# Hybrid attention and state-space encoder layer: scores of both heads in one product over zero-padded q, accumulators evicted bank by bank, and work moved between the stages

## Chip, cores and metric

One Trainium2 chip; the program runs on 8 of its cores. The time is that of the device, in microseconds, of the slowest core; the time of a kernel is the median of its runs.

## The reference, cut to what matters

One encoder layer is applied to a prompt of 16384 tokens and four samples of 4096, of width 1024, conditioned on a vector c.

```
mod = silu(c) @ W_ada + b_ada            # 6 x 1024: shift, scale, gate, twice
h   = RMSNorm(x) * (1 + scale1) + shift1
q, k, v, u = split(h @ W_in)             # 4 x 512
attn = dilated centred windows, 8 heads x 64, rotary q and k,
       (window, dilation) = (128, 1), (512, 4), (2048, 16), merged by their denominators
ssm  = S5 in both directions on u (32 groups x 16 channels, 64 complex states), then GLU
x = x + gate1 * ([RMSNorm(attn) | RMSNorm(ssm)] @ W_o)
h = RMSNorm(x) * (1 + scale2) + shift2
x = x + gate2 * ((silu(h @ W1) * (h @ W3)) @ W2)
y = RMSNorm(x)
```

## The kernel before, in words

Each core owns 4096 tokens and computes 1024 more on either side for the attention windows; for the state-space part it also projects the u of 12288 other tokens. The program has stages, with a barrier over the five engines after each (`stage_end`, line 137). Inside a stage each engine has a function of its own that issues its instructions in a fixed order written out by hand; semaphores tie them. SyncE (SP) and GpSimd (POOL) issue most of the DMAs, ScalarE (ACT) a few.

Stage 0 (`sp_0`, `dve_0`, `act_0`) loads 15 small constants on ScalarE's queue, streams 8 pieces of w_ada and 8 of w_in of 1 MB through the ring `wring`, makes the modulation of the first norm and the scaled bf16 weights `win_b`.

Stage A projects 36 tiles of 512 tokens: 24 of other tokens (u alone), 8 own ones (q, k, v, u) and 4 of the halo. During the own tiles the other four blocks of the modulation are made on the side: POOL loads 32 pieces `wst` of w_ada (`pool_a_wld`), ScalarE scales each by a value of silu(c) (`act_a_mod`), POOL adds them up (`pool_a_mod`) and stores the sums to `accd`. POOL's queue also carries the stores of q, k and v, ScalarE's the projections' evictions.

Stage C1 (`sp_c1`, `pool_c1`, `pe_c1`, `act_c1`, `dve_c1`) runs 32 pairs of products for the chunk states of the scan: SyncE loads VD, Xs, the pieces `Uc` of u and, in one DMA of 6 MB, the table `Wl`; POOL makes `Dm`, TensorE `ps_e` and `ps_g`, VectorE the sums with `Wl` (line 1300). At its end 32 products (line 1264, 64 records) turn `accd` into modulation columns.

Stage B is the attention. Four pairs of heads p; in each, 48 groups: units d16 of four groups (dilation 16) first, then units d14 of eight (four of dilation 1, four of dilation 4). A group has 1024 score columns: three blocks of keys for each of two heads. `pe_b` computes the scores of group n (line 1057, six products with 64 rows, one head on the upper and one on the lower half), then the products with v of group n - 2 (line 1074) into `acc_ps` (four PSUM banks). ScalarE exponentiates (line 1086), VectorE multiplies by the mask into `pTm` (line 1112) and runs one step of the scan over 128 chunks (`dve_c2_step`, four operations of 128x64). At the end of a unit the accumulator is emptied: for d16 VectorE copies head 0 (line 1122) and ScalarE head 1 to `acc16`; for d14 VectorE adds `acc16` and head 0 into `accsb` (line 1131), ScalarE copies head 1, VectorE adds again, and `accsb` is stored. POOL issues 44 DMAs that cast w1 and w3 to bf16 (line 1039).

```
1064: un = 8 * p + (u if kind == "d16" else 4 + u)
1071: if gi == 0 and un > 0:
1072:     e.wait_ge(s_evA if h == 0 else s_evB, un)
```

Stage C3 makes the state-space output and stores it to `g_s`. Stage E loops over 8 tiles of 512 tokens: gate, norms, W_o, FFN (lines 1759 and 1782). It begins with the four loads of `gt` from `g_s` (`sp_e_gt`, line 1646); `pool_e` issues the loads of the second residual tile and of w2 at the same time.

## Time and profile before

| | us |
|---|---|
| median of 3 runs | 2697.68 (2694.98 to 2914.4) |
| profiled execution, its own time | 2703.75 |
| its span, slowest core (core 5) | 2702.2 |
| shortest span of a core (core 1) | 2613.0 |
| stage 0, to the first projection of A | 0 to 121 |
| own tiles of stage A | 440 to 718 |
| stage C1 | 799 to 937 |
| stage B, barrier to the first product with v, and the rest | 937 to 975, 975 to 1371 |
| stage C3 | 1371 to 1520 |
| stage E, start to the first FFN product, and the rest | 1520 to 1620, 1620 to 2702 |

Over the whole span TensorE is busy 2185.1 us (81%), VectorE 1263.5 (47%), ScalarE 1120.6 (41%) and POOL 743.0 (27%). A share over the whole span mixes stages with different limits, so the profile is read by stage: which engine is full there, and what ends the idle time of the engine that is to be full. "Granted clock" is TensorE's, 1.00 being 2.4 GHz and 0.50 being 1.2.

### The profile page before, as it was taken

The page shows a single profiled execution, that of the slowest core. Times are in us where ns is not written, and L with a number is a line of the kernel's source. Part 1 is how long each engine was busy: PE and PEld are TensorE (multiplying, and loading weights), DVE is VectorE, ACT ScalarE, POOL GpSimd, SP SyncE. Part 2 cuts the span into 40 slices and gives each one's busy share as a digit, 9 for nine tenths or more (in the row PEclk, how much of TensorE's full clock was granted, in tenths as well). Part 3 has the DMA queues.
Part 4 walks back from the last instruction along what each step waited for, and adds up shares of the span by engine and source line. Part 5 has one row for each costly group of instructions (what it writes and reads, how often), then busy time and mean ns, then how long its engine had stood idle before and what let it go on. Part 6 is the DMA issues. An engine that isn't in the chain of part 4 may idle for free.

```text
span 2702.2 us, 39200 instructions; the slowest of 8 cores (2613.0 to 2702.2 us)
## 1 busy us (share of the span) xinstructions
PE 2185.1 (81%) x12254; PEld 1084.6 (40%) x12254; DVE 1263.5 (47%) x2497; ACT 1120.6 (41%) x1432; POOL 743.0 (27%) x771
## 2 busy tenths in 40 slices
PE   0399978888955847777848359999999999999997
PEld 0255534443422424444425214444444444444443
DVE  4533337666753748777546234242424242424221
ACT  2276754443413435556655133343434343434321
POOL 2166933344514602000015121121212121212101
PEclk9999998999987857578669769999999999999998
DMA  6689886888879599841465734363636364535150
GB/s 184 214 284 300 283 265 151 173 184 165 162 85 280 149 208 110 156 121 25 88 180 136 174 76 128 91 192 89 191 90 192 89 191 90 190 91 179 56 164 32
DMA packets 233159, 419.49 MB, mean 155 GB/s; under 512 B 94656, under 2 KB 138720, under 8 KB 222848
## 3 DMA queue, kind: packets, MB, share of 16 engines
q1 hardware_dynamic: 161872, 313.66, 40.5%
q0 software_dynamic: 70352, 103.10, 19.4%
q8 instruction: 106, 1.74, 0.3%
q14 instruction: 93, 0.76, 0.1%
q10 hardware_dynamic: 736, 0.23, 0.0%
HBM read 354.31 MB, written 92.18 MB: 165 GB/s over the span
## 4 chain that ended last, share of the span: by engine, by line
PE 57%; DMA 17%; DVE 8%; issue 7%; ACT 4%; SPq 4%; POOL 2%; ACTq 0%; DVEq 0%; POOLq 0%
PE ps_h L1759 22%; PE ps_h L1782 11%; PE pj_ps L733 5%; DMA Us<-uo 5%; PE ps_fr L1739 4%; PE ps_acc L1074 4%; PE ps_s L1057 3%; DMA wst<-w_ada 3%; DMA g_s<-ysb 3%; PE pj_ps L730 2%; DMA gt<-g_s 2%; PE ps_g L1258 1%; DMA vd<-v_s 1%; SPq L1209 1%; DMA v_s<-vo 1%
## 5 line engine op out<-in xcount | busy, mean ns | idle before, releaser
L1759 PE MATMUL ps_h<-h2T,w 128*128 128x512 bf16 x2816 | 623.1, 381 | 7.2 <-ACT h2T L1860 4.6
L1685 POOL TENSOR_TENSOR sacc<-sacc,sqr 128x512 f32<-128x512 f32 x160 | 202.6, 1266 | 845.4 <-ACT sqr L1801 836.8
L1759 PEld LDWEIGHTS ps_h<-h2T,w 128*128 128x128 bf16 x2816 | 275.7, 98 | 352.7 <-issue 27.5
L1976 DVE TENSOR_TENSOR actT<-ps_h,silu 128x512 bf16<-128x512 f32 x176 | 121.7, 691 | 409.5 <-PE ps_h L1759 273.3
L1782 PE MATMUL ps_h<-actT,w_b 128*128 128x512 bf16 x1408 | 305.2, 380 | 0.0
L1086 ACT ACTIVATE pT<-ps_s 128x1024 bf16<-128x1024 f32 x192 | 196.7, 1026 | 204.6 <-PE ps_s L1057 186.2
L1074 PE MATMUL ps_acc<-pTm,vd 128*65 128x128 bf16 (+1 forms) x1280 | 191.6, 320 | 110.3 <-DVE acc L1122 44.6
L1879 ACT ACTIVATE silu<-ps_h 128x512 f32<-128x512 f32 x176 | 104.8, 595 | 377.1 <-PE ps_h L1759 350.2
L733 PE MATMUL pj_ps<-xn,win_b 128*128 128x512 bf16 x1088 | 250.5, 381 | 0.7 <-DVE vo L900 0.7
L1074 PEld LDWEIGHTS ps_acc<-pTm,vd 128*65 128x65 bf16 x1280 | 131.7, 151 | 190.4 <-issue 186.9
L1782 PEld LDWEIGHTS ps_h<-actT,w_b 128*128 128x128 bf16 x1408 | 137.7, 98 | 166.2
L1112 DVE TENSOR_TENSOR pTm<-pT,maskT 128x1024 bf16<-128x1024 bf16 x192 | 132.5, 690 | 110.5 <-ACT pT L1086 110.1
L733 PEld LDWEIGHTS pj_ps<-xn,win_b 128*128 128x128 bf16 x1088 | 106.0, 98 | 131.7 <-issue 12.4
L1057 PE MATMUL ps_s<-qT,kT 64*128 64x128 bf16 (+1 forms) x1152 | 142.9, 365 | 13.8 <-DMA qT<-qT_s 13.5
L1801 ACT ACTIVATE sqr<-xq 128x512 f32<-128x512 f32 x112 | 68.0, 626 | 203.6 <-DVE xq L1998 195.0
L1998 DVE SCALAR_TENSOR_TENSOR xq<-ps_h,modc,xq 128x512 f32<-128x512 f32 x64 | 48.1, 751 | 222.3 <-PE ps_h L1782 222.3
L864 DVE TENSOR_TENSOR utm<-pj_ps,rsb 128x512 f32<-128x512 f32 x96 | 65.6, 692 | 154.9 <-ACT uo L785 79.9
L733 PE MATMUL pj_ps<-xb,win_b 128*128 128x512 bf16 x576 | 134.0, 385 | 0.0
L763 ACT ACTIVATE xb<-xt 128x2048 bf16<-128x2048 f32 x60 | 113.5, 1899 | 27.9 <-DVEq L139 17.3
L1300 DVE SCALAR_TENSOR_TENSOR junkc<-ps_g,Wl 128x256 f32<-128x256 f32 x192 | 68.6, 421 | 75.3 <-DMA Wl<-W_s 54.5
L730 PE MATMUL pj_ps<-win_b,xn 128*128 128x512 bf16 x384 | 97.3, 410 | 1.6 <-DVE t L886 1.6
L785 ACT ACTIVATE uo<-utm,qkub 128x512 bf16<-128x512 f32 x96 | 65.9, 712 | 65.3 <-DMA Us<-uo 41.3
(227 smaller groups left out, 3117.1 us busy)
## 6 DMA issues: line engine op xcount, KB each, us to landing
xt<-xothT SPq DMA_DIRECT2D x24, 2048.0 KB, 12.0
w<-w1b SPq DMA_DIRECT2D x176, 256.0 KB, 3.2
w<-w3b SPq DMA_DIRECT2D x176, 256.0 KB, 4.0
xt<-xaT SPq DMA_DIRECT2D x12, 2048.0 KB, 14.7
wst<-w_ada POOLq DMA_DIRECT2D x32, 512.0 KB, 7.4
Uc<-Us SPq DMA_DIRECT2D x64, 256.0 KB, 4.4
xq<-xres POOLq DMA_DIRECT2D x8, 2048.0 KB, 10.7
y_out<-xq POOLq DMA_DIRECT2D x32, 512.0 KB, 5.5
```

Source lines behind the costliest of these rows:

```text
L730: i = e.matmul(out=pj_ps[n % 4][:], lhsT=xn[b][:, kc, cc * 128:(cc + 1) * 128], rhs=win_b[:, kc, 1024:1536], start=(kc == 0), stop=(kc == 7))
L733: i = e.matmul(out=pj_ps[n % 4][:], lhsT=win_b[:, kc, col0:col0 + 128], rhs=x_b(ti)[:, kc, :] if is_oth[ti] else xn[b][:, kc, :], start=(k ...
L763: e.activation(out=x_b(ti)[:, ks, :], in_=xt[ti % 2][:, ks, :], func=AF.Copy).then_inc(s_xc, 1)
L1057: i = e.matmul(out=s_ps[n % 2][:, h, c0:c0 + w], lhsT=kT[p % 2][64 * h:64 * h + 64, sl(kbase, 128, d)], rhs=qT[p % 2][64 * h:64 * h + 64, ...
L1074: i = e.matmul(out=o_ap, lhsT=varr[d][p % 2][:, chunk, r, 65 * h:65 * h + 65], rhs=pTm[m % 3][:, h, cols_], start=(h, bank) not in started ...
L1086: e.activation(out=pT[n % 3][:], in_=s_ps[n % 2][:], func=AF.Exp, scale=0.125).then_inc(s_ex, 1)
L1112: e.tensor_tensor(out=pTm[n % 3][:], in0=pT[n % 3][:], in1=maskT[:].unsqueeze(1).to_broadcast([128, 2, 512]), op=ALU.mult).then_inc(s_pm, 1)
L1685: e.tensor_tensor(out=sacc[i % 2][:], in0=sacc[i % 2][:], in1=sqr[g % 2][:], op=ALU.add).then_inc(s_add, 1)
L1739: i = e.matmul(out=fr_bank("W", tt, fc)[:], lhsT=wo[:, kc, fc * 128:(fc + 1) * 128], rhs=rhs, start=(kc == 0), stop=(kc == 7))
L1759: i = e.matmul(out=h_bank(tt, 2 * j + wi)[:], lhsT=w13[k % NW][:, wi, kc, :], rhs=h2T[:, kc, :], start=(kc == 0), stop=(kc == 7))
L1782: i = e.matmul(out=h_bank(tt, 44 + fc)[:], lhsT=w2_b[:, j, fc * 128:(fc + 1) * 128], rhs=actT[:, j, :], start=(j == 0), stop=(j == NFC - 1))
L1976: e.tensor_tensor(out=actT[:, j, :], in0=h_bank(tt, 2 * j + 1)[:], in1=silu[k % 2][:], op=ALU.mult).then_inc(s_act, 1)
```

## The change

In stage 0 SyncE waits for the 15 small loads after its first ring load. The four later blocks of the modulation move from stages A and C1 into B: `waT`, transposed on the host, comes in 32 loads on ScalarE's queue, VectorE multiplies each by silu(c) on all partitions and sums along the row. The casts of w1 and w3 are spread over A (14) and B (30). At the end of A SyncE loads VD, Xs and three `Uc`; `Wl` comes in four chunks; k, q and v of the first pair are loaded in C1. In B q lies in a tile with two halves, each head on its own rows and zeros in the other's (set by POOL), so that three products with all 128 rows give the scores of both heads; exponentials and mask work in place on `pT`, the mask being stored twice as wide; the scan moves to POOL (`pool_c2`); d16 accumulators are emptied one bank after every second group, d14 ones by VectorE's additions into `acc16`, bank 0 after the last group and bank 1 one group later; stores go from `acc16`. In C3 three of the four `gt` loads of the first tile are issued after waits for the stores of `g_s`; the fourth stays at the start of E, where POOL waits for `gt` before its loads, and VectorE's first two steps change places. Tiles are placed anew in SBUF for this.

```diff
+    w_ada = din("w_ada", [D, 2 * D])
+    waT = din("waT", [32, 128, 1024])
...
                 e.dma_start(out=wring[n % 6][:], in_=src).then_inc(s_wr[n % 6], 16)
+                if n == 0:
+                    e.wait_ge(s_ld0, 240)
...
+            e.wait_ge(s_us, 512)
...
+                        e.dma_start(out=VD[64 * comp:64 * comp + 64, c2, j2, :, :].rearrange("p q k -> p (q k)"),
+                                    in_=P8_s.ap()[64 * j2:64 * j2 + 64, a_ * 288:(a_ + 1) * 288]).then_inc(s_vd, 16)
...
+                for j2 in range(2):
+                    e.dma_start(out=Xs[64 * comp:64 * comp + 64, j2, :, :].rearrange("p q x -> p (q x)"),
+                                in_=Xb_s.ap()[64 * j2:64 * j2 + 64, comp * 4096:(comp + 1) * 4096]).then_inc(s_vd, 16)
+            for qq in range(3):
+                sp_uc(e, qq)
+            e.wait_ge(s_vd, 192)
+            for qq in range(3):
+                e.wait_ge(s_uc[qq], 64)
...
-        def pool_a_wld(e, n):
-            cb, kc = divmod(n, 8)
-            e.dma_start(out=wst[n % 2][:], in_=w_ada.ap()[kc * 128:(kc + 1) * 128, 2048 + cb * 1024:3072 + cb * 1024]).then_inc(
-                s_wal[n % 2], 16)
...
-                e.tensor_tensor(out=accw[:], in0=accw[:], in1=wst[n % 2][:], op=ALU.add).then_inc(s_pa, 1)
...
-            e.activation(out=accw[:] if kc == 0 else wst[n % 2][:], in_=wst[n % 2][:], func=AF.Copy,
-                         scale=silu_c[:, kc:kc + 1]).then_inc(s_am, 1)
+        def pool_cast(e, n):
+            if n and n % 10 == 0:
+                e.wait_ge(s_wffn, 16 * n)
+            wsrc, wdst, j = (w1, w1b, n // 2) if n % 2 == 0 else (w3, w3b, n // 2)
+            e.dma_start(out=wdst.ap()[j], in_=wsrc.ap()[:, j * 128:(j + 1) * 128].rearrange(
+                "(kc p) f -> p kc f", p=128)).then_inc(s_wffn, 16)
 
...
+                if is_own[ti] and t < 9:
+                    for q in range(2):
+                        pool_cast(e, 2 * (ti - NOTH) + q)
...
+            e.dma_start(out=mDc[:], in_=consts.ap()[:, 1280:1344]).then_inc(s_mD, 16)
+            e.wait_ge(s_mD, 16)
...
-                if is_own[ti] and k % 2 == 1:
-                    act_a_mod(e, 4 * (ti - NOTH) + k // 2)
...
-                qT.append(sb(f"qT{i}", [128, SEG], BF16, pb))
+                qT.append(sb(f"qT{i}", [128, 2, SEG], BF16, pb))
...
-            maskT = sb("maskT", [128, 512], BF16, pb)
-            pT = [sb(f"pT{i}", [128, 2, 512], BF16, pb) for i in range(3)]
-            pTm = [sb(f"pTm{i}", [128, 2, 512], BF16, pb) for i in range(3)]
+            maskT = sb("maskT", [128, 1024], BF16, pb)
...
-            accsb = [sb(f"accsb{i}", [65, 2, 1024], F32, pb) for i in range(2)]
...
+            e.dma_start(out=kT[i][:], in_=kT_s.ap()[p * 128:(p + 1) * 128, :]).then_inc(s_kq[i], 16)
+            for h in range(2):
+                e.dma_start(out=qT[i][64 * h:64 * h + 64, h, :],
+                            in_=qT_s.ap()[p * 128 + 64 * h:p * 128 + 64 * h + 64, :]).then_inc(s_kq[i], 16)
...
+                    e.dma_start(out=srow[:], in_=bass.AP(cvec, 0, [[0, 128], [1, 1024]])).then_inc(s_srow, 16)
+                    sp_b_kq(e, 1)
+                    sp_b_v(e, 1)
...
+                    e.wait_ge(s_evA, 2 * (8 * p + 4 + u + 1))
+                    e.wait_ge(s_evB, 2 * (8 * p + 4 + u + 1))
...
-                        e.dma_start(out=attn_s.ap()[2 * p + h, :, c0:c0 + 1024], in_=accsb[un % 2][0:64, h, :]).then_inc(s_ao[un % 2], 16)
+                        e.dma_start(out=attn_s.ap()[2 * p + h, :, c0:c0 + 1024], in_=acc16[0:64, h, c0:c0 + 1024]).then_inc(s_ao, 16)
...
+            e.memset(qT[1][64:128, 0, :], 0.0).then_inc(s_qz, 1)
+            e.wait_ge(s_qz, 3)
+            e.memset(qT[1][0:64, 1, :], 0.0).then_inc(s_qz, 1)
+            for o, c, w in ((0, 640, 128), (256, 768, 128), (512, 768, 256)):
+                e.dma_start(out=maskT[:, o:o + 2 * w].rearrange("p (h n) -> p h n", h=2),
+                            in_=bass.AP(consts, c, [[1344, 128], [0, 2], [1, w]])).then_inc(s_mask, 16)
+            e.wait_ge(s_qz, 4)
+            pool_c2(e)
...
-                    for ci, (c0, w, qb) in enumerate(((0, 128, 0), (128, 256, 0), (384, 128, 1))):
+                    for ci, (o0, w, qb) in enumerate(((0, 128, 0), (512, 256, 0), (256, 128, 1))):
                         kbase = r + HALO - 64 * d + 128 * d * (b0 + ci)
-                        for h in range(2):
-                            i = e.matmul(out=s_ps[n % 2][:, h, c0:c0 + w], lhsT=kT[p % 2][64 * h:64 * h + 64, sl(kbase, 128, d)],
-                                         rhs=qT[p % 2][64 * h:64 * h + 64, sl(qbase + 128 * d * qb, w, d)],
-                                         start=True, stop=True, skip_group_check=True)
+                        i = e.matmul(out=s_ps[n % 2][:, o0 // 512, o0 % 512:o0 % 512 + 2 * w].rearrange("p (h n) -> p h n", h=2),
+                                     lhsT=kT[p % 2][:, sl(kbase, 128, d)], rhs=qT[p % 2][:, :, sl(qbase + 128 * d * qb, w, d)],
+                                     start=True, stop=True, skip_group_check=True)
                     i.then_inc(s_sc, 1)
...
-                            e.wait_ge(s_evA if h == 0 else s_evB, un)
+                        if gi in (0, 2) and un > 0:
+                            e.wait_ge(s_evA if h == 0 else s_evB, 2 * un - 1 + gi // 2)
...
-                            i = e.matmul(out=o_ap, lhsT=varr[d][p % 2][:, chunk, r, 65 * h:65 * h + 65], rhs=pTm[m % 3][:, h, cols_],
+                            i = e.matmul(out=o_ap, lhsT=varr[d][p % 2][:, chunk, r, 65 * h:65 * h + 65], rhs=pT[m % 3][:, p_cols(h, cols_)],
...
+        def act_b_wat(e, n):
+            if n >= 2:
+                e.wait_ge(s_mw, n - 1)
+            e.dma_start(out=wat[n % 2][:], in_=waT.ap()[n]).then_inc(s_wal[n % 2], 16)
+
...
+            act_b_wat(e, 0)
+            act_b_wat(e, 1)
+            e.wait_ge(s_srow, 16)
+            e.activation(out=srow[:], in_=srow[:], func=AF.Silu).then_inc(s_srow, 1)
...
+                        e.wait_ge(s_pvB, n - 2)
+                    e.activation(out=pT[n % 3][:], in_=s_ps[n % 2][:].rearrange("p a n -> p (a n)"), func=AF.Exp, scale=0.125).then_inc(s_ex, 1)
+                    if n % 5 == 4 and n // 5 < 30:
+                        act_b_wat(e, n // 5 + 2)
...
-                    if gi == ng - 1:
+                    if kind == "d16" and gi % 2 == 1:
...
+                        if p and u == 0 and gi == 1:
+                            e.wait_ge(s_ao, 256 * p)
+                        ev16(e, e.activation, 1, u, gi // 2, func=AF.Copy).then_inc(s_evB, 1)
+
+        def ev16(e, op, h, u, bank, **kw):
+            r0 = 4 * u + 2 * bank
+            return op(out=acc16[:, h, :].rearrange("p (q r) -> p r q", r=16)[:, r0:r0 + 2, :],
+                      in_=acc_ps[0:65, h, bank * 512:(bank + 1) * 512].rearrange("p (r q) -> p r q", q=256), **kw)
+
+        def dve_b_ev14(e, p, u, bank):
+            c0 = u * 1024 + bank * 512
+            if u == 0 and bank == 0:
+                e.wait_ge(s_evA, 2 * (8 * p + 4))
+                e.wait_ge(s_evB, 2 * (8 * p + 4))
+            for h in range(2):
+                e.tensor_tensor(out=acc16[:, h, c0:c0 + 512], in0=acc_ps[0:65, h, bank * 512:(bank + 1) * 512],
+                                in1=acc16[:, h, c0:c0 + 512], op=ALU.add).then_inc(s_evA if h == 0 else s_evB, 1)
...
-                    e.tensor_tensor(out=pTm[n % 3][:], in0=pT[n % 3][:], in1=maskT[:].unsqueeze(1).to_broadcast([128, 2, 512]),
+                    e.tensor_tensor(out=pT[n % 3][:], in0=pT[n % 3][:], in1=maskT[:],
...
+                    if n % 5 == 2 and n // 5 < 32:
+                        k = n // 5
+                        if k == 0:
+                            e.wait_ge(s_srow, 17)
+                        e.wait_ge(s_wal[k % 2], 16 * (k // 2 + 1))
+                        e.scalar_tensor_tensor(out=wat[k % 2][:], in0=wat[k % 2][:], scalar=1.0, in1=srow[:], op0=ALU.mult,
+                                               op1=ALU.mult, accum_out=macc[:, k:k + 1]).then_inc(s_mw, 1)
+                if n > LOOK and seq[n - LOOK - 1][1][0] == "d14" and seq[n - LOOK - 1][1][2] == 7:
+                    dve_b_ev14(e, seq[n - LOOK - 1][0], seq[n - LOOK - 1][1][1], 1)
...
+                    if kind == "d14" and gi == 7:
+                        e.wait_ge(s_pvB, m + 1)
+                        dve_b_ev14(e, p, u, 0)
+            dve_b_ev14(e, 3, 3, 1)
+            e.wait_ge(s_mw, 32)
+            e.tensor_tensor(out=modc[:, 16:48], in0=macc[:], in1=cols[:, C_BADA + 16:C_BADA + 48],
+                            op=ALU.add).then_inc(s_dv0, 1)
...
+            for w in range(4):
+                for dr in range(2):
+                    qs = slice(16 * dr + 4 * w, 16 * dr + 4 * w + 4)
+                    e.dma_start(out=Wl[:, :, qs, :], in_=W_s.ap()[:, :, qs, :]).then_inc(s_wl[w], 16)
...
+            for qq in range(3, 16):
+                e.wait_ge(s_g, 2 * (qq - 2))
+                sp_uc(e, qq)
+                if qq == 8:
+                    sp_b_kq(e, 0)
+                if qq == 10:
+                    sp_b_v(e, 0)
+            e.wait_ge(s_ld1, 48)
...
+            e.wait_ge(s_D, 64)
+            e.memset(qT[0][64:128, 0, :], 0.0).then_inc(s_qz, 1)
+            e.wait_ge(s_qz, 1)
+            e.memset(qT[0][0:64, 1, :], 0.0).then_inc(s_qz, 1)
...
-            e.wait_ge(s_ld1, 64)
-            for j in range(32):
-                i = e.matmul(out=mod_ps[:, j:j + 1], lhsT=acc1[:, j * 128:(j + 1) * 128], rhs=ones_f[:, 0:1],
-                             start=(j == 0), stop=(j == 31), skip_group_check=True)
...
+        def pool_c2(e):
...
+            for st in range(127):
...
+                if st % 4 == 3 and 14 + st // 4 < 44:
+                    pool_cast(e, 14 + st // 4)
+            own()
...
-                if 20 <= g < 20 + NW:
+                if 20 <= g < 24:
                     sp_e_w13(e, g - 20)
+                if g in (12, 20, 28):
+                    e.wait_ge(s_yst[0], 16 * (g - 4) // 2)
+                    e.wait_ge(s_yst[1], 16 * (g - 4) // 2)
+                    sp_e_gt(e, 0, g // 8 - 1)
...
-            sp_e_gt(e, 0)
+            sp_e_gt(e, 0, 3)
+            sp_e_w13(e, 4)
...
+            e.wait_ge(s_gt, 64)
             e.dma_start(out=xq[1][:], in_=xres.ap()[1]).then_inc(s_xq[1], 16)
...
+            dve_e_at(e, 0)
             dve_e_gb(e, 0)
-            dve_e_at(e, 0)
```

## Rows read from the trace of the kernel before

**Rows 1.** The chain of waits over the whole span: start us, us, what

```profile
10.15 24.91 DMA ones_f<-consts
143.24 3.45 PE pj_ps L733 x16
926.69 9.54 PE ps_mod L1264 x64
940.22 35.06 DMA vd<-v_s
1520.58 43.33 DMA gt<-g_s
```

**Rows 2.** By stretch: length, busy PE, PEld, DVE, ACT, POOL, clock, DMA, GB/s

```profile
440.00:718.00 278.00, 244.42 (x1220) 112.97 (x1219) 190.50 (x248) 120.30 (x144) 111.24 (x101) 0.94 0.81 168
799.00:937.00 138.00, 93.90 (x640) 45.60 (x640) 69.24 (x386) 49.38 (x96) 66.66 (x65) 0.82 0.69 204
975.00:1371.00 396.00, 307.48 (x2414) 181.04 (x2414) 276.72 (x732) 233.76 (x220) 28.33 (x33) 0.71 0.61 107
```

**Rows 3.** Waits between 440 and 718 us (own tiles): total us, times, longest

```profile
ACT wst L643 <- DMA wst<-w_ada: 38.9, 7, 8.2
PE sw_ps L707 <- ACT qraw L803: 32.5, 8, 7.3
```

**Rows 4.** Busy time by stretch, stage C1 in two parts

```profile
799.00:860.00 61.00, 21.00 (x118) 7.86 (x120) 12.84 (x72) 11.66 (x22) 21.11 (x21) 0.67 0.91 273
860.00:927.00 67.00, 63.69 (x466) 28.62 (x461) 53.86 (x300) 37.32 (x74) 45.56 (x44) 0.98 0.58 172
```

**Rows 5.** Waits over the whole span

```profile
PE ps_acc L1074 <- DVE acc L1122: 44.6, 16, 3.7
PE ps_acc L1074 <- DVE accsb L1131: 42.5, 15, 3.9
```

**Rows 6.** DMA issues: count, KB each, median us to landing

```profile
Uc<-Us SPq DMA_DIRECT2D x64, 256.0 KB, 4.4
Wl<-W_s SPq DMA_DIRECT2D x1, 6144.0 KB, 29.2
```

**Rows 7.** Timeline of PE in stage B: start us, us, operation, count, idle before

```profile
1054.44 0.63 PE L1074 MATMUL ps_acc<-pTm,vd 128*65 128x128 bf16 x6
1056.56 0.63 PE L1057 MATMUL ps_s<-qT,kT 64*128 64x128 bf16 x6
1057.12 1.06 PE L1074 MATMUL ps_acc<-pTm,vd 128*65 128x128 bf16 x8
1058.12 0.40 PE L1057 MATMUL ps_s<-qT,kT 64*128 64x128 bf16 x6
1058.44 1.06 PE L1074 MATMUL ps_acc<-pTm,vd 128*65 128x128 bf16 x8
1065.10 1.04 PE L1074 MATMUL ps_acc<-pTm,vd 128*65 128x128 bf16 x6 [3.88 <-DVE accsb L1131]
...
1086.30 1.14 PE L1057 MATMUL ps_s<-qT,kT 64*128 64x128 bf16 x6
1087.37 1.06 PE L1074 MATMUL ps_acc<-pTm,vd 128*65 128x128 bf16 x6
```

**Rows 8.** Groups of instructions in stage B: busy us, mean ns, idle before

```profile
L1086 ACT ACTIVATE pT<-ps_s 128x1024 bf16<-128x1024 f32 x189 | 193.7, 1026 | 180.6 <-PE ps_s L1057 162.2 <-DVE pTm L1112 17.1
```

**Rows 9.** Groups of POOL, and its timeline in stage A

```profile
L1039 POOL DMA_DIRECT2D w3b<-w x22 | 18.9, 1323 | 40.7 <-issue 17.8 <-DMA w1b<-w 14.3 <-DMA w3b<-w 8.7
...
128.14 0.30 POOL L552 TENSOR_TENSOR wB<-Wt,Asq 128x64 f32<-128x64 f32 x1
128.58 0.32 POOL L552 TENSOR_TENSOR Wt<-wA,wB 128x64 f32<-128x64 f32 x1
```

**Rows 10.** Busy time by stretch, stage B at dilation 1 and 16

```profile
1058.00:1061.00 3.00, 2.98 (x34) 2.10 (x34) 2.58 (x11) 2.40 (x3) 0.00 (x0) 1.00 1.47 243
1085.90:1089.00 3.10, 3.10 (x20) 1.53 (x20) 1.90 (x8) 2.06 (x3) 1.56 (x2) 0.50 1.36 147
```

More of the change, by code:

```diff
@@ L447, in build @@
         s_wal = [sem(f"s_wal{i}") for i in range(2)]
-        s_am = sem("s_am")
-        s_pa = sem("s_pa")
-        s_acd = sem("s_acd")
+        s_mw = sem("s_mw")
+        s_mD = sem("s_mD")
+        s_vd = sem("s_vd")
+        s_uc = [sem(f"s_uc{i}") for i in range(3)]
+        s_srow = sem("s_srow")
         N_TAB = 128
@@ L493, in build @@
             ud = sb("ud", [128, 4, 8, 512], BF16, pa2)
-            wst = [sb(f"wst{i}", [128, 1024], F32, pa2) for i in range(2)]
-            accw = sb("accw", [128, 1024], F32, pa2)
         pa.close()
@@ L527, in sp_a_cs, with sp_uc @@
             e.dma_start(out=cs_t[b][:, 1, :], in_=sinT.ap()[:, t * TA:(t + 1) * TA]).then_inc(s_cs[b], 16)
+        def sp_uc(e, qq):
+            for sg_ in range(4):
+                e.dma_start(out=Uc[qq % 3][:, sg_, :, :], in_=Us.ap()[sg_, 2 * qq:2 * qq + 2].rearrange(
+                    "g p n -> p g n")).then_inc(s_uc[qq % 3], 16)
         def sp_a(e):
@@ L930, in build @@
         s_evB = sem("s_evB")
-        s_addB = sem("s_addB")
-        s_ao = [sem(f"s_ao{i}") for i in range(2)]
+        s_ao = sem("s_ao")
+        s_qz = sem("s_qz")
         psc = ExitStack()
@@ L1008, in sp_b @@
                 if p == 0:
-                    for i in range(2):
-                        e.dma_start(out=kT[i][:], in_=kT_s.ap()[i * 128:(i + 1) * 128, :]).then_inc(s_kq[i], 16)
-                        e.dma_start(out=qT[i][:], in_=qT_s.ap()[i * 128:(i + 1) * 128, :]).then_inc(s_kq[i], 16)
-                        sp_b_v(e, i)
+                    e.dma_start(out=srow[:], in_=bass.AP(cvec, 0, [[0, 128], [1, 1024]])).then_inc(s_srow, 16)
+                    sp_b_kq(e, 1)
+                    sp_b_v(e, 1)
                 for u in range(4):
@@ L1571, in build @@
             actT = sb("actT", [128, NFC, 512], BF16, pp_)
+            w13 = [sb("w13e", [128, 2, 8, 128], BF16, pp_)]
+            gt = sb("gt", [128, 4, 512], F32, pp_)
             wo = sb("wo", [128, 8, D], BF16, pp_)
@@ L1574, in build @@
             xq[0] = sb("xq0", [128, 8, 512], F32, pp_)
-            w13 = [sb(f"w13{i}", [128, 2, 8, 128], BF16, pp_) for i in range(NW)]
+            w13 = [sb(f"w13{i}", [128, 2, 8, 128], BF16, pp_) for i in range(NW - 1)] + w13
             fr_ps = [ps(f"ps_fr{i}", [128, 512], F32, pp_) for i in range(2)]
@@ L1640, in h_bank, with sp_e_gt @@
             return h_ps[(52 * tt + u) % 6]
-        def sp_e_gt(e, tt):
+        def sp_e_gt(e, tt, cc0=None):
             if tt:
                 e.wait_ge(s_sn, 4 * tt)
-            for cc in range(4):
+            for cc in range(4) if cc0 is None else [cc0]:
                 e.dma_start(out=gt[:, cc, :].rearrange("p (s n) -> p s n", s=8), in_=bass.AP(
```

202 lines of the change are left out of this document (62 added, 140 removed).

## The prediction

> **What bounds the kernel now.** I read the cores first, then the busy time in stretches cut at the stage boundaries, then the chain of waits inside each stretch. The slowest core's span is 2702.2 us and the profiled execution took 2703.75, some 6 above the median of the three runs (2697.68); the sum below is made against 2703.75 and the 6 is taken off at the end. From 1620 us on the FFN keeps TensorE busy, and the diff leaves it alone; everything it touches lies before. The reader should see four kinds of loss there. First, waits for loads at stage starts: the small constants of stage 0 land only after 24.9 us, stage B starts behind 35.1 us of loads, stage E behind 43.3 us for `gt` [rows 1]. Second, in the own tiles of stage A TensorE is busy 244 of 278 us [rows 2]; the rest is waits that lead back over ScalarE's queue to the loads of `wst` [rows 3]. Third, stage C1 spends its first 61 us at 273 GB/s with TensorE busy for 21, and the other 67 us with TensorE busy for 63.7 [rows 4], then 9.5 us of modulation products [rows 1]. Fourth, in stage B TensorE is busy 307 of 396 us [rows 2], and nearly all that is missing are two waits for the eviction of the accumulators, 44.6 and 42.5 us [rows 5].
>
> **Part by part.** *Stage 0.* SyncE waits for the 15 small loads after the first ring load. They land about 5 us after their start, as four `Uc` pieces of 256 KB do [rows 6], and not 24.9: -20. Bounds: 0, if the ring loads held back are then late themselves, and -21.
>
> *Stage A, own tiles.* The 32 loads of `w_ada`, the 32 scalings and the 28 additions leave. TensorE's 33.6 us of idle time [rows 2] go nearly whole, since the load waits of `wst` alone are 38.9 us of ScalarE's time, and TensorE's wait behind ScalarE's queue 32.5 [rows 3]; a faster clock after fewer pauses (0.94 granted now) gives some 6 more: -40. Bounds: -20, if the 14 casts that POOL's queue gets here and the stores share the old fate, and -44. At the end of the stage 15 loads and a wait on them are added on queues that are done: +4 (0 to +15), since the stores of `v_s` run there anyway.
>
> *Stage C1.* The products for `mod` go (9.5, rows 1). The 12 loads of VD and Xs and three `Uc` are there already, so the 61 us with 21 busy [rows 4] shrink to the time of one `Wl` quarter. What is late next: DMA has 13 x 1 MB `Uc`, 6.3 MB `Wl` [rows 6] and 6.5 MB of stage B's first q, k, v, together 26.4 MB, which at 273 GB/s [rows 4] take 97 us; TensorE needs about 67 + 8 at full clock. I take 102 for 138: -36. Bounds -47 (TensorE at its own pace) and -23 (230 GB/s).
>
> *Stage B, start.* 38.6 us from the barrier to the first product with v, 35.1 of it one load [rows 1]. That load is now made in C1; left are the broadcast of `cvec`, a SiLU, the first exponential with its table and the mask: by the 1.03 of an exponential [rows 8] and loads of 4 to 5 us as `Uc`'s [rows 6] about 12, so -26 (-18 to -31).
>
> *Stage B, scores.* Now six K=64 products, the two heads on the two halves of the rows, stream 512 columns on each half side by side. In a group of dilation 16 they take 1.07 us from their start to the first PV product (1086.30 to 1087.37), 0.56 at dilation 4 (1056.56 to 1057.12), 0.32 at dilation 1 (1058.12 to 1058.44) [rows 7]. TensorE's ordinary K=128 products take 3.45 us for 16 x 512 columns, 2.37 columns a ns [rows 1]; so 0.32 holds 0.21 of stream and 0.11 of change-over. I take as much for the way back from PV to scores, 0.22 together. Merged, the 1024 columns stream one after the other: +0.94 (d 16), +0.45 (d 4) and +0.21 (d 1) in 64 groups each; that all products then use all rows saves the two change-overs, -0.22 in each of the 192. Per group +0.72, +0.23, -0.01: +60 us. Nothing in the trace shows a strided K=128 stream. From above: the change-overs stay, +102. From below: the strided columns cost as in the pair, because two streams read in turn through one port; then only d 1 grows, 64 x 0.21 - 42 = -29. I take +60, as the row for K=128 is the nearest.
>
> The Trainium skill, "TensorE: Matmul & The Clock Gate", Part 3: Packing small matmuls, says that small products on distinct row groups run at the same time in one array and that this is the gain of packing, which speaks against merging. By it the sum is the +60 to +102 above, and six products with 1024 columns in 0.32 us, more than one stream of 2.37 columns a ns could carry, agree.
>
> *Stage B, evictions.* 16 units of d 16 and 16 of d 1 and 4 cost TensorE 87 us, 2.2 to 3.9 each (3.88 in the row at 1065.10) [rows 5, 7]. Bank by bank, the d 16 evictions lie behind two further groups of over 2 us: nothing is left. After a d14 unit the next unit's first PV waits for two additions over half the width; half of 2.8 less the scores put ahead of it, 1.0 each: 16. So -71. VectorE also loses the scan (127 steps) and gets 32 multiply-sums; ScalarE keeps an exponential of 1.026 [rows 8] in groups of 1.3 or more, so neither becomes the bound. +60 - 71 = -11 for the main part, 385 instead of 396. Bounds -100 and +31; the clock is a rival (below).
>
> *POOL in stage B* gets the scan: two independent and two dependent operations, then the next step. By 128x64 operations in stage 0 to A (0.30 long; 0.44 to the start of a dependent one) [rows 9] a step is 0.30 + 3 x 0.44 = 1.62, 127 of them 206, with 30 casts at 1.32 each 40 [rows 9], the input stage some 17, start and waits of casts some 40: about 300, hidden by 385.
>
> *C3 and E.* C3 gets four w13 loads it had and three `gt` loads behind waits for stores in SyncE's queue: +3 (0 to +10). At the start of E one `gt` load instead of four, ahead of POOL's 2 MB and 5.6 MB loads: from 43.3 [rows 1] to some 4.4 as a 256 KB `Uc` piece [rows 6], at most a quarter, 10.8. -39, and -1 for the order of VectorE's first steps: -40 (-30 to -44). What is late next is the attention row's load.
>
> Sum: -20 - 40 + 4 - 36 - 26 - 11 + 3 - 40 = -166. 2703.75 - 166 = 2538; minus 6 for the median: **2532**.
>
> **Rivals.** *R1, the merged product streams strided columns as the pair did.* Then scores are -29, not +60: 89 less, of which the chain exponential, mask, PV takes some back; about 2532 - 70 = 2462. For: strides of 32 and 8 bytes already slow the stream (1.07 and 0.56 against 0.32), so the limit is in reading, not in the array. Against: d 1 streams at the array's own rate. Chance 0.10.
>
> *R2, stage B's clock falls.* Units of d 1 and 4 run partly at a granted 1.00, d 16 at 0.50 though TensorE was busy without a pause [rows 10]. If the former stay at 1.2 GHz, d 1 scores of 1024 columns take 0.43 more, and a PV of d 1, 0.63 long at 1054.44, takes the 1.06 of the slow d 16 group at 1087.37 [rows 7]: 64 x 0.86 = 55, of which slow units before already had perhaps a third: 2532 + 37 = 2569. Chance 0.15.
>
> *R4, DMA takes back half.* The own tiles are at 0.81 of DMA share, the first part of C1 at 0.91 [rows 2, 4]; casts and refills queue: half of -40 and of -36 return, 2570. Chance 0.13.
>
> *R3, slower than before: the scan on POOL becomes stage B's end.* POOL's steps would run beside VectorE's masks, whose operands both lie in SBUF. At 99 + 127 s us it is hidden up to s = 2.25 us a step, and the total passes that of before when it is 166 longer, at s = 3.56; at 3.7 B's main part is 569 long and the time is about 2716. Against: the row gives 1.62 [rows 9], and it would have to more than double. Chance 0.03.
>
> The Trainium skill, "GPSIMD Engine Reference", Key points, states that GpSimd shares its SBUF interfaces with VectorE and contends with instructions of two SBUF inputs; by it R3 would not be idle talk, though no run here shows the scan beside the masks.
>
> *The change doesn't do what it says*: the evictions' waits stay, for example because the mask in place ties exponential, mask and PV into one ring of three tiles. 87 - 16 = 71 return: 2603. Chance 0.04.
>
> **How the numbers follow.** The likeliest, with terms as taken and their small bounds, has 0.55: 2532, its own range 2503 to 2562. R1, R2, R4, R3 and the failed edit hold the other 0.45. The range 2455 to 2595 leaves out R3, most of the failed edit and half of R1's low side, under 0.2. Faster by over 2% means below 2643; all but R3 and mixtures of failures lie there: 0.94 faster, 0.03 within 2%, 0.03 slower. Some 2% is about what a measurement of this kernel can tell from no change.
>
> **What would show it.** Right: pitch of the own tiles near 33 us with no wait on `wst`; C1 near 102 with DMA at 250 GB/s or more; in B scores of d 16 about 1.9 us, no gap between scores and PV, waits on evictions near 16 in all; POOL done before 350 us of B; E's first FFN product 40 us sooner after the barrier. Wrong: d 16 scores near 1.0 (R1), granted clock 0.5 through B (R2), DMA waits in the own tiles or in C1 (R4), a barrier wait for POOL at the end of B (R3).

## The result, and the profile after

The changed kernel takes 2583 us (median of four runs, 2576 to 2592); against runs of the kernel before on the same chips the ratio is 0.958, 95% interval 0.952 to 0.964. It is faster by 4.2%, where 2532, or 6.1%, was forecast. That is above the 2503 to 2562 of the likeliest case and inside the whole range of 2455 to 2595.

The cores of the profiled execution first: the slowest and the fastest.

```profile
core 0: 2590.5 us, clock 0.918
core 2: 2543.4 us, clock 0.924
```

They lie 47 us apart, and in the profile before 89. Part of that spread is made in the stretch of the other tiles, up to the first own `ud`, where the change does nothing: 294 to 321 us by core here, 301 to 319 before. So stages, not spans, are compared: on each core a stage is cut where the first or last instruction of one name stands in the trace, and the means over the eight cores are worked out from these. "Again" is the same kernel on a second chip (a run below).

| stretch | before | after | again | forecast of the change |
|---|---|---|---|---|
| start to first `gr_ps` | 120.8 | 104.9 | 104.4 | -20 |
| to first own `ud` (other tiles) | 309.2 | 309.2 | 304.0 | 0 |
| own tiles, to last `ud` | 264.1 | 233.1 | 231.1 | -40 |
| end of A, to first `ps_e` | 102.3 | 113.7 | 103.1 | +4 |
| C1, first `ps_e` to last `ps_g` | 102.6 | 113.8 | 112.3 | -36 |
| last `ps_g` to first PV of B | 45.6 | 28.1 | 28.1 | -26 |
| B, first to last PV | 396.8 | 382.2 | 382.1 | -11 |
| to last `ysb` of C3 | 133.0 | 136.7 | 137.5 | +3 |
| to first `ps_h` of E | 96.4 | 56.2 | 56.1 | -40 |
| to the end | 1086.3 | 1085.2 | 1085.5 | 0 |
| sum of the lengths | 2657 | 2563 | 2544 | -166 |

The time follows the slowest core, which lay 45 us above the mean before and 27 here. The forecast's C1 ran from barrier to barrier and so holds part of the two stretches beside it; in this table only the three together can be set against it. They were to give back 58 us. They cost 5 in the first profile and gave 7 in the second. Every other row is within 9 us of its forecast. Cut at the barriers as the forecast was, that is where the next stage issues its first load, the three terms stand by themselves (means over the eight cores):

| stretch | before | after | again | forecast of the change (bounds) |
|---|---|---|---|---|
| end of A, last `ud` to the barrier | 82.8 | 111.3 | 100.8 | +4 (0 to +15) |
| C1, barrier to barrier | 132.7 | 119.3 | 117.8 | -36 (-47 to -23) |
| barrier to first PV of B | 34.9 | 25.0 | 24.9 | -26 (-18 to -31) |

Each of the three lies outside its own bounds: the end of A grew by 18 to 29 us, C1 gave 13 to 15, the start of B 10.

Busy time by stretch on core 0: length, then busy us and instructions of PE, PEld, DVE, ACT, POOL, then granted clock, DMA share, GB/s. The first three lines answer to [rows 2].

```profile
425.00:664.00 239.00, 232.93 (x1218) 110.86 (x1217) 168.51 (x246) 92.19 (x116) 47.05 (x60) 0.99 1.36 140
782.00:902.00 120.00, 87.85 (x576) 35.70 (x576) 66.44 (x371) 49.22 (x96) 71.94 (x65) 0.84 0.77 223
931.00:1315.00 384.00, 350.15 (x1847) 203.51 (x1847) 242.86 (x348) 221.85 (x221) 271.60 (x549) 0.78 0.63 133
```

The own tiles are now all TensorE: 232.9 of 239 busy, 0.99 granted. On six of the eight cores the stretch is 231 to 232 long, and in the second profile 231 on all eight, so it stands at its floor. In B TensorE is busy 350 of 384 us where it was 307 of 396: 43 us more of busy time in a shorter stretch. The DMA share of this view can pass 1, as it does here. C1 is what moved too little: 32 us of its 120 have TensorE idle. What it waited for there, and at the start of B (us in total, times, longest):

```profile
DVE junkc L1320 <- DMA Wl<-W_s: 49.9, 1, 49.9
...
PE ps_g L1282 <- DMA Uc<-Us: 25.7, 3, 11.0
DVE pT L1137 <- DMA maskT<-consts: 25.4, 1, 25.4
...
ACT L1099 <- DMA srow<-cvec: 10.1, 1, 10.1
```

The 49.9 of VectorE begin in the stage before and end 1.7 us after the first `Gx` that it could have used, so they cost little; the 25.7 of TensorE are three stops for pieces `Uc`, and the mask is the last thing that the first group of B waits for. The chain of waits from the end of A to B says where both come from (start us, us, what):

```profile
702.03 28.01 DMA v_s<-vo
...
745.56 26.42 DMA v_s<-vo
772.61 5.20 DMA mDc<-consts
...
805.07 9.45 DMA Uc<-Us
...
853.71 10.51 SPq L1004
867.26 7.84 DMA Uc<-Us
...
913.50 16.51 DMA maskT<-consts
```

These two stores of v take 26 to 28 us, while the loads put at the end of A are under way; the median of the 16 stores at the end of A is 22.5 us here (664 to 782 us) and was 11.9 before (718 to 821 us, core 5). In C1 SyncE's queue spends 10.5 us in issuing one load of v for the first pair (line 1004), and the next `Uc` comes behind it. The mask is 16.5 us on its way, among the loads of the second pair.

Stage B on TensorE, timeline of core 0, at dilation 16 and at dilation 1, to be held against [rows 7]:

```profile
1031.38 2.04 PE L1067 MATMUL ps_s<-qT,kT 128*128 128x256 bf16 x3
1033.24 1.03 PE L1084 MATMUL ps_acc<-pT,vd 128*65 128x128 bf16 x6
1034.07 2.03 PE L1067 MATMUL ps_s<-qT,kT 128*128 128x256 bf16 x3
...
1006.85 0.64 PE L1067 MATMUL ps_s<-qT,kT 128*128 128x256 bf16 x3
1007.33 1.04 PE L1084 MATMUL ps_acc<-pT,vd 128*65 128x128 bf16 x8
1008.16 0.64 PE L1067 MATMUL ps_s<-qT,kT 128*128 128x256 bf16 x3
```

From the start of the scores to PV it is 1.86 us at dilation 16 (1.07 before) and 0.48 at dilation 1 (0.32); from PV to the next scores it is 0.83 in both (1.00 before). The wait that answers to [rows 5], between 931 and 1315 us, is one row where there were two of 44.6 and 42.5:

```profile
PE ps_acc L1084 <- DVE acc L1128: 26.0, 34, 2.7
```

### The profile page after: what moved, and what is told of

Read it like the earlier page. It is cut to its first block, busy times and chain, and to the rows that moved or that the text cites. A ratio compares the mean times of both kernels' runs of the same rounds, so it can differ in the third digit from the quotient of the medians.

```text
span 2590.5 us, 37807 instructions; the slowest of 8 cores (2543.4 to 2590.5 us)
## 1 busy us (share of the span) xinstructions
PE 2216.5 (86%) x11614; PEld 1099.3 (42%) x11614; DVE 1191.1 (46%) x2038; ACT 1080.6 (42%) x1403; POOL 934.0 (36%) x1285
## 4 chain that ended last, share of the span: by engine, by line
PE 72%; DMA 12%; DVE 5%; issue 4%; ACT 3%; SPq 3%; POOL 1%; ACTq 0%; DVEq 0%; POOLq 0%
PE ps_h L1781 23%; PE ps_h L1804 12%; PE pj_ps L734 10%; PE ps_s L1067 7%; DMA Us<-uo 5%; PE ps_fr L1761 4%; PE ps_acc L1084 4%; PE pj_ps L731 3%; DMA g_s<-ysb 2%; DMA v_s<-vo 2%; PE gr_ps L692 2%; PE ps_fr L1749 1%; PE ps_fr L1740 1%; PE ps_g L1282 1%; DVE acc L1128 1%
## 5 line engine op out<-in xcount | busy, mean ns | idle before, releaser
L1781 PE MATMUL ps_h<-h2T,w 128*128 128x512 bf16 x2256 | 502.3, 380 | 5.1 <-ACT h2T L1882 4.7
L1781 PEld LDWEIGHTS ps_h<-h2T,w 128*128 128x128 bf16 x2256 | 220.9, 98 | 280.4 <-issue 19.5
L1067 PE MATMUL ps_s<-qT,kT 128*128 128x256 bf16 (+1 forms) x576 | 243.4, 541 | 17.0 <-ACT pT L1105 13.6
L1137 DVE TENSOR_TENSOR pT<-pT,maskT 128x1024 bf16<-128x1024 bf16 x192 | 139.6, 729 | 156.1 <-ACT pT L1105 130.5
L1084 PE MATMUL ps_acc<-pT,vd 128*65 128x128 bf16 (+1 forms) x1280 | 176.3, 300 | 39.6 <-DVE acc L1128 26.0
L1084 PEld LDWEIGHTS ps_acc<-pT,vd 128*65 128x65 bf16 x1280 | 139.7, 144 | 157.6 <-issue 145.7
L1781 PE MATMUL ps_h<-h2T,w13e 128*128 128x512 bf16 x560 | 126.6, 379 | 0.0
L764 ACT ACTIVATE xb<-xt 128x2048 bf16<-128x2048 f32 x60 | 113.6, 1900 | 26.7 <-DVEq L139 16.9
L1320 DVE SCALAR_TENSOR_TENSOR junkc<-ps_g,Wl 128x256 f32<-128x256 f32 x192 | 68.7, 421 | 94.0 <-DMA Wl<-W_s 49.9
L804 ACT ACTIVATE qraw<-pj_ps,qkub 128x512 bf16<-128x512 f32 x80 | 54.9, 686 | 126.2 <-PE pj_ps L734 116.1
```

The source lines that it names most:

```text
L764: e.activation(out=x_b(ti)[:, ks, :], in_=xt[ti % 2][:, ks, :], func=AF.Copy).then_inc(s_xc, 1)
L1067: i = e.matmul(out=s_ps[n % 2][:, o0 // 512, o0 % 512:o0 % 512 + 2 * w].rearrange("p (h n) -> p h n", h=2), lhsT=kT[p % 2][:, sl(kbase, 12 ...
L1084: i = e.matmul(out=o_ap, lhsT=varr[d][p % 2][:, chunk, r, 65 * h:65 * h + 65], rhs=pT[m % 3][:, p_cols(h, cols_)], start=(h, bank) not in ...
L1137: e.tensor_tensor(out=pT[n % 3][:], in0=pT[n % 3][:], in1=maskT[:], op=ALU.mult).then_inc(s_pm, 1)
L1781: i = e.matmul(out=h_bank(tt, 2 * j + wi)[:], lhsT=w13[k % NW][:, wi, kc, :], rhs=h2T[:, kc, :], start=(kc == 0), stop=(kc == 7))
```

## The experiments

Each is the changed kernel with one edit, unless it says otherwise; the last two combine edits. Stage lengths are means over the eight cores as above. They are compared with the changed kernel run again, the first of the list, which the text calls the base run.

**The changed kernel again.** No edit.

> The changed kernel as it is, as the base of the others on the same chip. 0.958 of the kernel before, 0.95 to 0.965; stage lengths, mean over the eight cores, as in its first profile within 3 us where only TensorE sets them (own tiles 233, first ps_e to last ps_g 114, last ps_g to first PV 28, first to last PV 382), and within 10 us in the stretch of the other tiles (309), which DMA sets.

0.966 of the kernel before (0.960 to 0.973). All stretches that TensorE sets agree with the first profile within 2 us; the other tiles are 5 shorter, the end of stage A 11 shorter. So what DMA sets differs from execution to execution.

**Scores by six products again.**

```diff
-                        i = e.matmul(out=s_ps[n % 2][:, o0 // 512, o0 % 512:o0 % 512 + 2 * w].rearrange("p (h n) -> p h n", h=2),
-                                     lhsT=kT[p % 2][:, sl(kbase, 128, d)], rhs=qT[p % 2][:, :, sl(qbase + 128 * d * qb, w, d)],
+                        for h in range(2):
+                            i = e.matmul(out=s_ps[n % 2][:, h, c0:c0 + w],
+                                         lhsT=kT[p % 2][64 * h:64 * h + 64, sl(kbase, 128, d)],
+                                         rhs=qT[p % 2][64 * h:64 * h + 64, h, sl(qbase + 128 * d * qb, w, d)],
```

The mask and `p_cols` follow, with each head's 512 columns in a bank of its own.

> Only the scores are put back to six products with 64 rows, a head on each half; the padded q, the bank-by-bank evictions and everything else stay. The prediction's term (the merged product streams its 1024 columns one after the other, +60 us on TensorE): first to last PV falls from 382 to 320-340, scores of a group at dilation 16 from 1.86 to about 1.07 us, the pauses between scores and PV come back (PV to next score 0.83 to 1.00). Rival R1 (a strided merged product costs what the pair did): first to last PV stays at 382 or grows by up to 42. A third outcome: TensorE gets its 60 us back but ScalarE's exponentials and the evictions then end last, first to last PV 350-370 with TensorE's waits on the evictions above 60.

First to last PV falls from 382.1 to 342.6, and the whole to 0.953 (0.945 to 0.961). So the merged product is the dearer one, by 39.5 us in this stage; R1 is out. It is just short of the first theory's 320 to 340, since new waits take part of the gain: from the first to the last PV TensorE waits 43.2 us for VectorE and ScalarE on core 5, and 32.7 on the same core in the base run. The way from PV to the next scores is 1.00 us again (1042.02 to 1043.02 on core 5). The first PV of C3 now comes later after the last of B, 17.1 us and not 9.9: POOL still scans when the attention is done. The timeline of POOL on core 5 there, when VectorE's masks have ended (last PV at 1241.4):

```profile
1246.45 0.32 POOL L1358 TENSOR_TENSOR hP<-Gx,A 128x64 f32<-128x64 f32 x1
1246.72 0.32 POOL L1359 TENSOR_TENSOR hQ<-Gx,A 128x64 f32<-128x64 f32 x1
1247.19 0.32 POOL L1361 TENSOR_TENSOR hP<-hP,hQ 128x64 f32<-128x64 f32 x1
1247.65 0.32 POOL L1363 TENSOR_TENSOR Gx<-hP,Gx 128x64 f32<-128x64 f32 x1
1248.11 0.32 POOL L1358 TENSOR_TENSOR hP<-Gx,A 128x64 f32<-128x64 f32 x1
```

One step alone is 1248.11 - 1246.45 = 1.66 us, near the 1.62 that the prediction took. Over the whole scan, in the same execution's groups between 880 and 1285 us, an operation takes 0.45 to 0.56 us in the mean:

```profile
L1359 POOL TENSOR_TENSOR hQ<-Gx,A 128x64 f32<-128x64 f32 x127 | 71.1, 560 | 0.0
L1358 POOL TENSOR_TENSOR hP<-Gx,A 128x64 f32<-128x64 f32 x127 | 68.6, 540 | 14.5 <-POOL Gx L1363 0.9
```

That it is the masks shows when single operations are set against what VectorE does meanwhile. On core 0 of the changed kernel, from the first PV on, the 145 operations of the scan that overlap a mask and nothing else of VectorE take 0.49 us in the mean. The 86 that overlap only an eviction, which has at most one input in SBUF, take 0.32, and so do the 173 that overlap neither these nor the sums with `wat`.

**The mask first.**

```diff
         def pool_b(e):
+            for o, c, w in ((0, 640, 128), (256, 768, 128), (512, 768, 256)):
+                e.dma_start(out=maskT[:, o:o + 2 * w].rearrange("p (h n) -> p h n", h=2),
...
             e.memset(qT[1][64:128, 0, :], 0.0).then_inc(s_qz, 1)
...
                     e.dma_start(out=srow[:], in_=bass.AP(cvec, 0, [[0, 128], [1, 1024]])).then_inc(s_srow, 16)
+                    e.wait_ge(s_mask, 48)
                     sp_b_kq(e, 1)
```

> The three mask loads are issued before POOL's zeros, and SyncE waits for them before it issues k, q and v of the second pair. If the mask is what made the start of stage B long: last ps_g to first PV from 28 to about 17, where the row of silu(c) is the next late thing, and the whole 11 us shorter (0.4%). If the loads of k, q, v and the row are as late by themselves: 28 within 2.

From last `ps_g` to first PV 28.1 falls to 16.3; 0.958 of before (0.951 to 0.966), 0.8% less than the base run with intervals that overlap, so the stage decides and not the ratio. From the barrier it is 13.2 us, near the 12 of the forecast. The longest wait for a DMA there is now ScalarE's for the row of silu(c), 9.7 us on core 4.

**No loads at the end of stage A.** The loads of VD, Xs, three `Uc` and `mDc` go to the start of C1, with the waits that the kernel before had there.

```diff
-            e.wait_ge(s_us, 512)
-            for comp in range(2):
...
         def sp_c1(e):
+            for comp in range(2):
...
+            e.wait_ge(s_vd, 192)
             for w in range(32):
```

> VD, Xs, the first three Uc and the small mask are loaded at the start of C1 again, not at the end of stage A. If these loads slowed the stores of v at the end of stage A: last ud to first ps_e falls from 114 to 100-106 (before: 102) although the loads now stand in it, and the stores of v land in 9-16 us and not 18-28; C1 itself (114) grows by 0-10. If the stretch is long for another reason: it grows by the loads, to 120-130.

Last `ud` to first `ps_e` falls from 103.1 to 96.9, C1 grows from 112.3 to 119.2; the whole, 0.964 (0.959 to 0.970), is the same. The stores of v in the tail of A, and the loads, on each kernel's slowest core, from its last `ud` to its first `ps_e` (KB each, median us to landing); with the loads at the end of A, then without:

```profile
Uc<-Us SPq DMA_DIRECT2D x12, 256.0 KB, 30.8
v_s<-vo POOLq DMA_DIRECT2D x16, 130.0 KB, 19.3
VD<-P_s SPq DMA_DIRECT2D x8, 72.0 KB, 19.0
```

```profile
Uc<-Us SPq DMA_DIRECT2D x12, 256.0 KB, 10.9
v_s<-vo POOLq DMA_DIRECT2D x16, 130.0 KB, 9.0
VD<-P_s SPq DMA_DIRECT2D x8, 72.0 KB, 2.4
```

The loads and the stores delay each other. In the other profiles of kernels that leave these stretches alone, last `ud` to first `ps_e` is 101.6 to 113.7 and C1 110.6 to 113.8. Both changes lie outside that spread, but their sizes are known to a few us only. Cut at the barrier, where these loads change sides, the shift is larger: the end of A falls from 100.8 to 78.3 us, and C1 grows from 117.8 to 140.9. What C1 gets from having its first pieces there (23 us), the end of A pays (22).

**C1's order of loads.**

```diff
-            for w in range(4):
+            def wl(w):
                 for dr in range(2):
...
+            for w in range(2):
+                wl(w)
...
                 sp_uc(e, qq)
-                if qq == 8:
+                if qq in (4, 7):
+                    wl(2 + (qq - 4) // 3)
+                if qq == 15:
                     sp_b_kq(e, 0)
-                if qq == 10:
                     sp_b_v(e, 0)
```

> In C1 alone: two of the four Wl chunks first, the others after the Uc of qq 4 and 7, and k, q and v of the first pair after the last Uc instead of after those of qq 8 and 10. If SyncE's order made TensorE wait three times for Uc (25.7 us): these waits fall under 8 us and first ps_e to last ps_g from 112 to 88-96, VectorE's sums then setting 2.55 us per product; last ps_g to first PV stays at 28 or grows by up to 8, as the first pair's loads land later. If the bytes set C1 (26 MB): 105-112 whatever the order.

First `ps_e` to last `ps_g` falls from 112.3 to 90.7, and of the waits for `Uc` on the slowest core 4.2 us are left. So what stands ahead of a `Uc` in SyncE's queue made the stops; the rival, 105 to 112 whatever the order, is out. The order also takes bytes out of the stretch, as most of the first pair's loads now follow it: 22.5 MB moved there, at 247 GB/s (769 to 860 us, core 1), where the changed kernel's first profile has 26.7 MB at 223 (782 to 902 us). So a part of the gain may be theirs. The other half of the expectation holds too, on its upper side: last `ps_g` to first PV grows from 28.1 to 38.2. At the start of B on core 1:

```profile
DVE pT L1137 <- DMA maskT<-consts: 37.6, 1, 37.6
...
ACT L1099 <- DMA srow<-cvec: 22.5, 1, 22.5
```

The first pair's loads now stand in front of the mask and of the row. Half of the 22 us is given back there; the whole is 0.957 (0.953 to 0.961).

**Both banks awaited before a unit.**

```diff
-                        if gi in (0, 2) and un > 0:
-                            e.wait_ge(s_evA if h == 0 else s_evB, 2 * un - 1 + gi // 2)
+                        if gi == 0 and un > 0:
+                            e.wait_ge(s_evA if h == 0 else s_evB, 2 * un)
```

> TensorE waits for both banks of an accumulator before the first group of a unit, as the kernel before did; the evictions themselves stay as they are. If waiting by bank is what took the stalls away (prediction: 71 of 87 us): first to last PV grows from 382 by 20-45 us, with TensorE's waits on the evictions from 26 to 50-70. Rival, the evictions became short enough by themselves, behind the longer scores: within 5.

First to last PV grows from 382.1 to 438.6, past the upper end of what was expected; 0.982 of before (0.974 to 0.990), from two runs. TensorE's waits for the evictions on core 6:

```profile
PE ps_acc L1084 <- DVE acc L1128: 54.8, 21, 4.5
...
PE ps_acc L1084 <- DVE acc L1119: 18.8, 16, 3.5
```

73.6 us against 25.9 on the same core of the base run. The wait by bank is what took the stalls away, and it is worth 56 us in this kernel. In the kernel before, where both banks of a d14 unit were emptied at once, the price need not be the same: here bank 1 is emptied one group later, and a unit that waits for both waits for that too.

**The scan on VectorE.** `pool_c2` is split as in the kernel before, its input stage goes ahead of VectorE's masks and its steps between them; POOL keeps the casts.

```diff
                                     op=ALU.mult).then_inc(s_pm, 1)
+                    if n < 127:
+                        dve_c2_step(e, n)
```

> The scan goes back to VectorE, between its masks, and POOL keeps the casts. If the scan's place matters: VectorE gets 110 us more on 243 and first to last PV grows from 382 to 392-410. Rival, TensorE's longer scores hide it: within 4, and the mask of 0.73 us falls to 0.69 or below since POOL no longer works beside it.

First to last PV grows to 415.6, again past what was expected. The mask on VectorE, without the scan on POOL (this run), and with it (the base run):

```profile
L1139 DVE TENSOR_TENSOR pT<-pT,maskT 128x1024 bf16<-128x1024 bf16 x191 | 131.2, 687 | 62.4 <-ACT pT L1106 61.1
```

```profile
L1137 DVE TENSOR_TENSOR pT<-pT,maskT 128x1024 bf16<-128x1024 bf16 x191 | 137.9, 724 | 131.0 <-ACT pT L1105 130.8
```

So the scan's move is worth 34 us, and VectorE pays 0.04 us a mask for it. The three prices of stage B, +40 for the merged product, -56 for the wait by bank and -34 for the scan's move, were each found with the other two in place; they don't add up to the stage's -15.

**Stage 0 without the wait**, `e.wait_ge(s_ld0, 240)` after the first ring load taken out.

> SyncE's wait for the small loads in stage 0 alone is taken away. Theory: stage 0 from 104.5 back to 119-121. Rival: the shorter stage 0 comes from the modulation's data having been cut, and it stays within 3.

Stage 0 goes from 104.4 back to 120.0; the rival is out. In its chain `ones_f` takes 25.08 us, where the changed kernel's has 8.56.

**POOL not waiting for `gt` in stage E**, `e.wait_ge(s_gt, 64)` taken out of `pool_e`.

> In stage E POOL no longer waits for gt before its loads of 2 and 5.6 MB; the three gt loads stay in C3. If POOL's loads in front were what made gt late: last store of C3 to the first copy of gt from 8 to 15-25. If four loads instead of one were: 8 to 11.

Last `ysb` to the first copy of `gt` stays at 8.3, where it was 45.7 before. POOL's wait did nothing; what is left as the cause is one load at the start of E instead of four. No run puts the four back, so that is argued and not shown.

**Combined.** Six products, the mask first, C1's order, and `mDc` loaded ahead of the wait for the stores of v.

> Six products, mask first, C1's order as in the run on C1, and the small mask of C1 loaded ahead of the wait for the stores of v. If the four losses are separate they add: -32 (scores less the wait for POOL's scan), -12, -16 and -5 from the changed kernel, which is 65 us or 2.5%: 0.935 to 0.945 of the kernel before, C3's start still waiting for POOL. If the time of one is given back in another: 0.95 or more.

0.940 of before, with a wide interval (0.922 to 0.959). C1 is 90.1 long, last `ps_g` to first PV 26.2, B 343.6; the start of C3 is 22.5 us after the last PV instead of 9.9. The slowest core falls from 2565 to 2511, 55 us, 10 short of the 65 expected. Of these 5 were for `mDc`, which brought nothing (34.3 us where the base run has 33.4 from the last `vo` to the first `ps_e`), and some 5 are the longer wait of C3 for POOL's scan: 12.6 us, where 7 were allowed for.

**Combined, with less for POOL.** The combined kernel without zeros in q, with three casts per own tile instead of two, and k and q of the first pair after the `Uc` of qq 13.

```diff
-            e.memset(qT[1][64:128, 0, :], 0.0).then_inc(s_qz, 1)
...
-                    for q in range(2):
-                        pool_cast(e, 2 * (ti - NOTH) + q)
+                    for q in range(3):
+                        pool_cast(e, 3 * (ti - NOTH) + q)
...
-                if qq == 15:
+                if qq == 13:
                     sp_b_kq(e, 0)
+                if qq == 15:
                     sp_b_v(e, 0)
```

> The combined kernel, and beside it no zeros written into q (six products never read the other half), 21 of the casts in stage A instead of 14, k and q of the first pair after the Uc of qq 13. If C3 waited 22 us for the scan because POOL had too much to do: POOL's part in stage B 7 + 6 + some 10 us shorter, last PV to the first product of C3 from 22 to 10-12, and the whole 10-14 us below the combined kernel, 0.93 to 0.94. If the scan's steps beside VectorE's masks set it: the steps stay at about 2.1 us and C3 still begins 15-20 us after the last PV. Own tiles stay at 231 if DMA has room there for 7 more casts, else they grow.

0.941 of before, now with 0.939 to 0.944: faster than the changed kernel. The own tiles take 231.9, last `ps_g` to first PV 15.5, C1 97.2. C3's start lies 10 us behind the last PV on three cores and 17 to 19 on five: between the two expectations. On core 2 the steps didn't get shorter:

```profile
L1355 POOL TENSOR_TENSOR hP<-Gx,A 128x64 f32<-128x64 f32 x127 | 65.1, 512 | 15.2 <-POOL Gx L1360 0.4
L1356 POOL TENSOR_TENSOR hQ<-Gx,A 128x64 f32<-128x64 f32 x127 | 64.4, 507 | 0.0
```

## Why the prediction was right and wrong

*The step that failed* is the block from the end of stage A to the first PV of B: +4 - 36 - 26 forecast, between +5 and -7 measured, which is nearly all of what is missing. Each of its three terms failed: +18 to +29 for +4, -13 to -15 for -36, -10 for -26. In all three the prediction left out what stands ahead of a load, or beside it, in the queues.

First, the start of B: "left are the broadcast of `cvec`, ... and the mask: ... about 12". The mask's three loads are issued by POOL behind 7 us of zeros (3.5 each) and land among the second pair's loads, 16.5 us later; from the barrier the start took 25 us and not 12. The load was taken at 4 to 5 us with nothing ahead of it. With the mask first it is 13.2.

Second, C1. "DMA ... 97 us; TensorE needs about 67 + 8" had two errors. The 67 us of [rows 4] are not all of TensorE's work: seven of the 32 groups of `ps_g` begin before 860 us in the trace, where that row starts, and the pace is 2.55 us a group before and after, so the floor is about 82 + 8; the run with another order has 90.7. And the loads were added up as bytes at a rate, though SyncE's queue hands them over in an order: three stops of 25.7 us in all for `Uc`. Of the two, the order is the larger one (21.6 us), but half of it comes back at the start of B as long as the mask stands behind. From barrier to barrier C1 is 102.3 us in that run, the 102 of the forecast, but by a floor and an order that the forecast did not have.

Third, the end of A. "Queues that are done" is wrong: the stores of v are still to come when the new loads start, and they land twice as late beside them. The prefetch moved its price and saved nothing: 22 us in one place, 23 in the other. With order and mask set right the block is 215 us long (the last run above), where the forecast makes it 193 of the 251 before; most of the rest is this end of A, 100 for 87.

*Stage 0* was right in its mechanism, -16 for -20. `ones_f` is 8.6 us under way, not 5.

*Own tiles*: -31 to -33 in the mean for -40. No run puts the loads of `w_ada` back, so the cause rests on the trace, where TensorE is busy 232.9 of 239 us. The term was sized on the slowest core, whose stretch was 278 us; the mean of the eight was 264, and in the base run all stand at 231. On core 5 itself it is 231 for 278. R4, that DMA takes part of this back, didn't happen here; in C1 it did, by order.

*Scores*: right in mechanism, and near in size. From the scores to PV the timeline has +0.79 at dilation 16, +0.34 at dilation 4 (0.90 for 0.56) and +0.16 at dilation 1. The change-over pause is there and merging saves it on the way back: 0.17 at dilation 16 and 4, and 0.10 behind a PV of dilation 1 (0.56 in the run with six products, 0.46 with three). Over 64 groups of each that is 54 us where 60 were forecast; the run with six products gained 39.5 of it and waited 10.5 more, which leaves 4. The Trainium skill, "TensorE: Matmul & The Clock Gate", Part 3: Packing small matmuls, states that small products in distinct row groups run side by side; the trace and the run with six products agree, and at these strides giving that up costs more than the pauses it saves.

*Evictions*: 87 us fell to 26, forecast 16; the wait by bank carries it (56 us). The whole stage made -15 for -11, and some of that is luck: the sum has no term for the scan's move, which was worth 34.

*R2*, a lower clock in B, went the other way: 0.78 granted for 0.71, with dilation 16 still at 0.50. *R3* didn't come, but its mechanism is there: a POOL operation of the scan takes 0.49 us beside VectorE's masks and 0.32 alone. The prediction's 1.62 a step came from a stretch without such masks, and in the changed kernel there was room for the difference. With six products, alone or combined, there isn't, and C3 waits. The Trainium skill, "GPSIMD Engine Reference", Key points, says that GpSimd shares its SBUF interfaces with VectorE and contends with instructions of two SBUF inputs; here the trace agrees, on both sides (0.724 against 0.687 us for a mask).

*Stage E*: -40 for -40. The chain over the start of E, where [rows 1] have 43.33:

```profile
1453.92 4.81 DMA gt<-g_s
```

The prediction's 4.4 for one load in place of four is borne out; POOL's wait, which it counted in, has no part in it. What sets the 78 us that the end of A keeps without the loads stays open.

## What to carry to other kernels

A load moved forward into another stage isn't free because that stage's engines are idle: write down, for each queue, what stands ahead of it and behind it, down to the smallest load that the next stage waits for. A floor read from a busy stretch must be checked by the number of items in that stretch against the number in the whole. In a change of many parts, try each alone where it can be: here stage 0, the own tiles, the waits by bank, the scan's move and the loads for E carried it, while the merged product, which gives the change its name, cost 40 us.
